# Two padding buffers in SBUF: where h, q and all that lies behind them begin

## The chip, the cores and the metric

One NeuronCore of a Trainium2 chip runs the program. The metric is the device time of one execution in microseconds (us). The kernel before takes 1744.16 us, the median of three runs (1744.08 to 1745.3).

## What is computed

One inference step of one encoder layer for two request groups that share weights: a prompt of 1024 tokens and eight streams of 16 tokens (1152 tokens in all, D = 1024 channels, all in float32).

```python
h = rmsnorm(x, g_pre_mix) * (1.0 + sc1) + sh1          # sc, sh, gt: from c @ w_ada
q, f, i, g, bg, cg, xv = jnp.split(h @ w_in, ...)       # seven blocks of 512 columns
o = gated linear recurrence over (q, f, i), 4 heads, state 128 x 128, in blocks
y_a = (rmsnorm(o, a_norm) * silu(g)) @ w_pa
y_b = (bg * causal_dwconv(cg * xv, width 3)) @ w_pb
ga, gb = jnp.split(jax.nn.sigmoid(h @ w_bgate), 2, axis=-1)
x = x + gt1 * rmsnorm((ga * y_a + gb * y_b) @ w_o, g_post_mix)
h = rmsnorm(x, g_pre_ffn) * (1.0 + sc2) + sh2
gate, val = jnp.split(h @ w_up, 2, axis=-1)             # 2 x 2816 columns
gate = causal_dwconv(gate, width 3)
x = x + gt2 * rmsnorm((silu(gate) * val) @ w_down, g_post_ffn)
```

It returns the new x of both groups and the new states of the recurrence and of both convolutions.

## The kernel before

Activations stand in SBUF with channels on the 128 partitions and tokens along the free dimension. The big products run on TensorE in float32r, an operand form of float32 in which one matmul of 128 x 128 weights and up to 512 columns is one instruction. To keep float32's precision each operand is split into a rounded half and a remainder, and each product is made in three passes (PASSES at L105: high x high, high x low, low x high). So buffers that matmuls read have a dimension of two halves and the type F32R: h, the modulated input ([128, 2, 8, 1152]); ws_halves, the streamed weights of the mixer; branch, the outputs of the two mixer branches; w_o_halves and w_o_ahead; wup_halves, wup_combined and h_combined of the up projection, which puts sums of blocks in the place of some block products. h_combined is used again in the down projection, for the hidden activations that come back from DRAM; there h holds the halves of w_down.

The stages, in order of time: the first 60 us load x, c and w_ada and make the first h; the input projection (method product of WeightStream, whose matmul is L185; the first ones at L678) with p_proj, p_levels_and_tokens and p_ring as outputs; the recurrence, from about 310 to 545 us, woven between products; the mixing loop from 545 to 840, in which h times w_bgate (p_levels_and_tokens) and branch times w_pa or w_pb (p_ring) take turns; w_o (L2505, L2524, output p_m) with transposes (L2516) until about 990; the up projection (L2558, L2578, output p_up) until 1466; the down projection (L2656, output p_down) until 1738. Matmuls of the mixer and the up projection have 384 moving columns (a third of the tokens), those of w_o and the down projection 512.

Each engine has its own list of instructions, written out by hand, and waits on semaphores. Loads and stores are issued by SyncE, a few by ScalarE. GpSimd, ScalarE and VectorE make the halves of weights and activations.

SBUF is laid out by sb (L95), which stacks tensors from the low end or, with side="right", from the high end down; closing an ExitStack gives the room back. Sizes per partition are rounded up to 32 bytes. On the left lie first the small constants (ident, ones, eps, param_cols, four of scale and shift, log_lower_bounds, new_conv, new_ffn), up to byte 8336, rounded to 8352. w_ada_first, 64 KB, begins there and is closed at once (L217, L218), so that its room is shared with what follows: a pad named before_h_is_aligned, h, middle, and from there the buffers of the stages. On the right lies q, and in front of it w_o_ahead, w_o_halves, and later in their place h_combined, wup_combined, wup_raw and gate_in.

In the kernel before, h begins at byte 8416 = 65 x 128 + 96 of each partition and q at 210912 = 1647 x 128 + 96 (the high end, 229344, is itself 96 past a multiple of 128). As nearly all sizes are multiples of 128, nearly every large buffer begins 96 bytes past a multiple of 128: also middle (82144), ws_raw, ws_halves, w_ada_slice, branch (144736), wup_halves, mlp_hidden, w_o_ahead, w_o_halves (145376), h_combined (174048), wup_combined, wup_raw. The exceptions: ident and ones (on a multiple), gates_by_k and conv_in (on a multiple, for they lie behind in_stream of 32 bytes), conv_in_samples (32 past), gate_in, new_conv (64 past), and w_ada_first (32 past).

```python
        wada_first = sb(before_h, "w_ada_first", [P, KD, 2 * D])
        before_h.close()
        sb(top, "before_h_is_aligned", [P, 12])
        h = sb(top, "h", [P, 2, KD, T], F32R)

        Q = sb(top, "q", [P, H, T], side="right")
        M = sb(top, "middle", [P, KD, T])
```

Of the kernel before, what the change touches and what calls it, by code (L numbers as in the profile page):

```python
# [20 lines left out]
P = 128  # L21
# [22 lines left out]
def build_trunk(nc, io):  # L44
# [26 lines left out]
    top = ExitStack()  # L71
    sems, kept, parts = {}, {}, [1]

    def sem(name):
        if name.startswith(("ws_", "late_")):
            if name not in kept:
                kept[name] = nc.alloc_semaphore(name)
            return kept[name]
        if name not in sems:
            sems[name] = nc.alloc_semaphore(f"{name}_part{parts[0]}")  # L80
        return sems[name]
# [13 lines left out]
    def sb(ctx, name, shape, dt=F32, side="left"):  # L95
        return ctx.enter_context(nc.sbuf_tensor(name, shape, dt, side=side))
# [100 lines left out]
    def groups(ps):  # L197
        return ps[:, :, 0:G]

    def by_group(ap):  # L200
        return ap.rearrange("p (g t) -> p g t", t=G)

    with top:
# [12 lines left out]
        before_h = ExitStack()  # L216
        wada_first = sb(before_h, "w_ada_first", [P, KD, 2 * D])  # L217
        before_h.close()  # L218
        sb(top, "before_h_is_aligned", [P, 12])
        h = sb(top, "h", [P, 2, KD, T], F32R)  # L220

        Q = sb(top, "q", [P, H, T], side="right")
        M = sb(top, "middle", [P, KD, T])

# [95 lines left out]
        with ctx:  # L320
# [5 lines left out]
            assert NPT == 2 * SLICES and ROUND == 2 * D  # L326
            xt = [wada[:, t // 2, t % 2 * D:(t % 2 + 1) * D] for t in range(NPT)] + [Q[:, 3, 0:D]]
            junk = sb(ctx, "squares", [P, D])
# [115 lines left out]
            def qfi_scalar(act):  # L444
# [38 lines left out]
                for i in range(2):  # L483
                    for n in range(2):
                        u, s, hd = i * 3, n, i * 2 + n
                        ws.arrived(act, u, s)
                        act.activation(by_group(Q[:, hd, :]), groups(ps[s]), ACT.Silu).then_inc(sem(f"qfi_pfree{s}"), 1)
                    act.preload_act_table_set("natural_log_exp_and_others")
# [257 lines left out]
        def heads(ap):  # L746
            return ap.rearrange("p (h t) -> p h t", h=H)

        def head(ap, hd):
            return ap[:, hd * P:(hd + 1) * P]  # L750
# [41 lines left out]
        def chunk_dve(dve, x, u, s, tok, levels, state_update, at_level):  # L792

            c = u * 2 + s
            L2, T1 = 2 * levels, levels + 1
            R_, K_, Q_ = R[:, s, :], Kc[:, s, :], Q[:, :, tok]
            dve.wait_ge(sem(x + "fin"), c * 2 + 1)
# [57 lines left out]
        def chunk_step(pe, x, u, s, tok, levels, step, inter, state_product):  # L855
# [10 lines left out]
            elif step == "diagonal":  # L866
                chunk_in(pe, x, u, s)
                pe.wait_ge(sem(x + "lnms"), c + 1)
                for hd in range(H):
                    last = pe.matmul(head(px, hd), head(Kc[:, s, :], hd), Q[:, hd, tok], start=True, stop=True)  # L870
                last.then_inc(sem(x + "diag"), 1)
# [239 lines left out]
        def tokens(c):  # L1111
            return slice(c * P, (c + 1) * P)
# [24 lines left out]
        def ring_sync(sp):  # L1137
            def load_prompt_chunk(c):
# [5 lines left out]
                for dst, src in ((RL[:, s, 0, :], kfv_scratch[1, :, :, tok]), (KQ[:, s, 0, :], kfv_scratch[0, :, :, tok]),  # L1144
                                 (KQ[:, s, 1, :], Q[:, :, tok]), (Vc[:, s, :], kfv_scratch[2, :, :, tok])):
                    sp.dma_start(heads(dst), src).then_inc(sem(f"p_in{s}"), 16)
# [124 lines left out]
        def ring_vector(dve):  # L1271
# [55 lines left out]
            def normed(c):  # L1327
                dve.wait_ge(sem("p_rs"), c + 1)
                dve.scalar_tensor_tensor(Q[:, :, tokens(c)], heads(po[:, :]), a_norm, heads(Kd[:, :]), ALU.mult, ALU.mult) \
                    .then_inc(sem("p_on"), 1)  # L1330
# [1385 lines left out]
```

## Time and profile before

| | |
|---|---|
| median of 3 runs | 1744.16 us |
| profiled execution | 1744.77 us, of which 1743.0 us span from the first to the last instruction |
| TensorE (PE) busy | 1702.2 us, 98% of the span |
| VectorE (DVE), GpSimd (POOL), ScalarE (ACT) busy | 852.8, 786.6, 577.7 us |
| moved by DMA | 214.60 MB, mean 123 GB/s |

A busy time is the union of an engine's instructions, so matmuls that overlap count once. The rows that follow in a later section name engine, source line, output tile and operands. A "mean ns" is the time of one instruction from its start to its modelled end. PEclk is the granted clock of TensorE as a share of 2.4 GHz.

### The profile page before, as it was taken

How to read it: one execution, taken by the hardware profiler on the slowest of the kernel's cores; microseconds unless marked ns; L12 is line 12 of the kernel's file. 1: busy time of each engine (PE TensorE's matmuls, PEld its weight loads, DVE VectorE, ACT ScalarE, POOL GpSimd, SP SyncE). 2: the span in 40 equal slices, each digit the busy share in tenths (PEclk: the TensorE clock that was granted, in tenths of full speed). 3: DMA queues.
4: the chain of work that ended last, by engine and by line, in shares of the span. 5: the costliest groups of instructions: out<-in, count | busy, mean ns of one | idle time of the engine just before them, and what ended most of it. 6: DMA issues, size and time to landing. Idle time of an engine off the chain costs nothing. (4 is left out here: it accounts for less than half of the span.)

```text
span 1743.0 us, 24387 instructions
## 1 busy us (share of the span) xinstructions
PE 1702.2 (98%) x9613; PEld 1600.1 (92%) x9613; DVE 852.8 (49%) x1036; ACT 577.7 (33%) x889; POOL 786.6 (45%) x441
## 2 busy tenths in 40 slices
PE   5999999999999999999899999999999999999998
PEld 2799998999999999999788999999999999888887
DVE  4520234767765111232335998888888886010101
ACT  3541411333333112000344534434444443342321
POOL 2522232111111333344354776666766665666561
PEclk9899999999999999999999999999999999999999
DMA  9465524122111111211322232233233237979570
GB/s 366 156 223 177 151 72 121 49 64 58 49 43 43 36 40 51 85 36 36 121 97 88 72 112 89 95 103 103 92 103 103 92 103 256 330 261 329 202 281 37
DMA packets 176595, 214.60 MB, mean 123 GB/s; under 512 B 7299, under 2 KB 150386, under 8 KB 173426
## 3 DMA queue, kind: packets, MB, share of 16 engines
q1 hardware_dynamic: 173474, 201.48, 34.3%
q10 hardware_dynamic: 3024, 11.80, 1.8%
q8 instruction: 65, 1.06, 0.3%
q14 instruction: 32, 0.26, 0.0%
HBM read 166.01 MB, written 45.14 MB: 121 GB/s over the span
## 5 line engine op out<-in xcount | busy, mean ns | idle before, releaser
L2578 PE MATMUL p_up<-h,wup_halves 128*128 128x384 f32 x1764 | 313.2, 334 | 1.0 <-POOL wup_halves L2032 0.7
L2578 PEld LDWEIGHTS p_up<-h,wup_halves 128*128 128x128 f32 x1764 | 306.3, 188 | 1.8 <-POOL wup_halves L2032 1.1
L2656 PE MATMUL p_down<-h,h_combined 128*128 128x512 f32 x1188 | 270.3, 389 | 0.7 <-ACT wup_raw L2246 0.4
L2656 PEld LDWEIGHTS p_down<-h,h_combined 128*128 128x128 f32 x1188 | 222.7, 188 | 47.6 <-POOL h L2074 1.5
L156 POOL TENSOR_TENSOR ws_halves<-ws_raw,ones 128x1024 fp32r<-128x1024 f32 (+1 forms) x48 | 78.2, 1628 | 371.3 <-PE p_levels_and_tokens L185 149.1
L185 PE MATMUL p_ring<-h,ws_halves 128*128 128x384 f32 x1152 | 228.6, 346 | 1.1 <-ACT middle L974 1.1
L2037 POOL TENSOR_TENSOR wup_combined<-middle,wup_combined 128x512 fp32r<-128x512 f32 x84 | 167.0, 1994 | 109.1 <-ACT wup_combined L2152 108.1
L185 PE MATMUL p_levels_and_tokens<-h,ws_halves 128*128 128x384 f32 x1152 | 202.6, 334 | 0.0
L185 PEld LDWEIGHTS p_ring<-h,ws_halves 128*128 128x128 f32 x1152 | 197.7, 189 | 5.0 <-issue 3.8
L185 PEld LDWEIGHTS p_levels_and_tokens<-h,ws_halves 128*128 128x128 f32 x1152 | 200.0, 188 | 0.5 <-issue 0.5
L2074 POOL TENSOR_TENSOR h<-middle,h 128x1024 fp32r<-128x1024 f32 x66 | 159.0, 2423 | 87.8 <-ACT h L2234 87.7
L2578 PE MATMUL p_up<-h_combined,wup_combined 128*128 128x384 f32 x756 | 137.9, 334 | 0.2 <-DVE q L2405 0.2
L2032 POOL TENSOR_TENSOR wup_halves<-wup_raw,wup_halves 128x512 fp32r<-128x512 f32 x84 | 118.2, 1429 | 33.4 <-ACT wup_halves L2145 33.4
L2578 PEld LDWEIGHTS p_up<-h_combined,wup_combined 128*128 128x128 f32 x756 | 131.6, 188 | 0.5 <-issue 0.5
L185 PEld LDWEIGHTS p_proj<-h,ws_halves 128*128 128x128 f32 x720 | 124.5, 188 | 7.5 <-issue 7.5
L185 PE MATMUL p_proj<-h,ws_halves 128*128 128x384 f32 x720 | 127.6, 336 | 0.0
L171 POOL TENSOR_TENSOR ws_halves<-ws_raw,ws_halves 128x1024 fp32r<-128x1024 f32 (+1 forms) x12 | 28.9, 2405 | 201.8 <-ACT ws_halves L166 201.8
L2234 ACT ACTIVATE h<-middle 128x1024 fp32r<-128x1024 f32 x66 | 69.2, 1058 | 149.6 <-PE p_down L2656 108.7
L2485 DVE TENSOR_TENSOR q<-p_down,q 128x512 f32<-128x512 f32 x8 | 5.5, 688 | 226.0 <-PE p_down L2656 226.0
L2145 ACT ACTIVATE wup_halves<-wup_raw 128x512 fp32r<-128x512 f32 x84 | 52.9, 632 | 155.8 <-PE p_up L2578 155.8
L185 PE MATMUL p_ring<-branch,ws_halves 128*128 128x384 f32 x576 | 104.0, 338 | 0.0
L159 POOL TENSOR_TENSOR ws_halves<-ws_raw,ws_halves 128x1024 fp32r<-128x1024 f32 (+1 forms) x48 | 99.9, 2082 | 3.8
(291 smaller groups left out, 2354.7 us busy)
## 6 DMA issues: line engine op xcount, KB each, us to landing
middle<-w_down SPq DMA_DIRECT2D x66, 512.0 KB, 3.9
hidden_scratch<-mlp_hidden SPq DMA_DIRECT2D x44, 576.0 KB, 2.8
h_combined<-hidden_scratch SPq DMA_DIRECT2D x66, 384.0 KB, 5.2
wup_raw<-w_up SPq DMA_DIRECT2D x42, 512.0 KB, 3.9
w_ada_slice<-w_ada SPq DMA_DIRECT2D x16, 1024.0 KB, 7.5
ws_raw<-w_in SPq DMA_DIRECT2D x28, 512.0 KB, 4.2
w_ada_first<-w_ada SPq DMA_DIRECT2D x8, 1024.0 KB, 17.7
ws_raw<-w_bgate SPq DMA_DIRECT2D x16, 512.0 KB, 4.1
```

What stands on the lines that cost most here:

```text
L156: pool.tensor_tensor(hi, raw, ones[:, 0:1].unsqueeze(1).to_broadcast([P, k, P]), ALU.mult) \
L159: pool.tensor_tensor(lo, raw, f32(hi), ALU.subtract).then_inc(sem(self.name + "_lo"), 1)
L171: pool.tensor_tensor(self.halves[:, s, 1, :k * P], self.raw[:, s, :k * P], f32(self.halves[:, s, 0, :k * P]), ALU.subtract).then_inc(sem(s ...
L185: last = pe.matmul(out[:, 0:G], self.halves[:, s, a, kt * P:(kt + 1) * P], moving[:, b, kt, g * G:(g + 1) * G], start=(j == 0 and kt == 0) ...
L2032: pool.tensor_tensor(wa[:, a, 1, :], wup_raw[:, a // 2, a % 2 * HK * P:(a % 2 + 1) * HK * P], f32(wa[:, a, 0, :]), ALU.subtract).then_inc( ...
L2037: pool.tensor_tensor(as_blocks(wsum[:, n, 1, :]), S_full[n], f32(as_blocks(wsum[:, n, 0, :])), ALU.subtract) \
L2074: pool.tensor_tensor(slot[:, 1], wd_raw[q % 4].rearrange("p (a n) -> p a n", a=2), f32(slot[:, 0]), ALU.subtract).then_inc(sem("wd_lo"), 1)
L2145: act.activation(wa[:, a, 0, :], wup_raw[:, n, a % 2 * HK * P:(a % 2 + 1) * HK * P], ACT.Copy) \
L2234: act.activation(wd_slot(q)[:, 0], wd_raw[q % 4].rearrange("p (a n) -> p a n", a=2), ACT.Copy) \
L2485: dve.tensor_tensor(part(gated[t % 2], 1), out_slot(t)[:, 1, :], part(gate[t // NPT], 1), ALU.mult) \
L2578: last = pe.matmul(pu[:, bank, 0:G], weights[:, a, kt * P:(kt + 1) * P], moving[:, b, kt, :], start=(opens and j == 0 and kt == 0), stop=( ...
L2656: last = pe.matmul(out_slot(t)[:, half, :], hidden[:, a, tile * P:(tile + 1) * P], weights[:, b, half, :], start=(f == 0 and j == 0), stop ...
```

## The change

The left pad grows from 12 to 20 floats, and a pad of 24 floats is put at the high end of SBUF, ahead of q. Nothing is ever read from or written to either.

```diff
-        sb(top, "before_h_is_aligned", [P, 12])
+        sb(top, "before_h_is_aligned", [P, 20])
         h = sb(top, "h", [P, 2, KD, T], F32R)
 
+        sb(top, "behind_q_is_aligned", [P, 24], side="right")
         Q = sb(top, "q", [P, H, T], side="right")
         M = sb(top, "middle", [P, KD, T])
```

The left pad takes 96 bytes in place of 64, so h begins at 8448 = 66 x 128, and everything behind it on the left moves up by 32 bytes. The right pad takes 96 bytes, so q begins at 210816 = 1647 x 128, and everything in front of it on the right moves down by 96. The large buffers named above then begin at multiples of 128. Behind in_stream, gates_by_k and conv_in are 32 past one and conv_in_samples 64; gate_in is 96 past. The small constants and w_ada_first stay where they were. Instructions, semaphores and DMAs are the same, apart from addresses.

## Rows read from the trace of the kernel before

**Rows 1.** The page, busy times of the engines over the span
```profile
span 1743.0 us, 24387 instructions
PE 1702.2 (98%) x9613; PEld 1600.1 (92%) x9613; DVE 852.8 (49%) x1036; ACT 577.7 (33%) x889; POOL 786.6 (45%) x441
```

**Rows 2.** Windows by stage; columns: stretch, us, busy by engine, PEclk, DMA share, GB/s
```profile
0.00:60.00 60.00, 38.37 (x204) 24.35 (x205) 34.18 (x58) 32.25 (x68) 14.83 (x31) 0.86 0.88 330
545.00:840.00 295.00, 295.00 (x1694) 295.00 (x1693) 67.34 (x66) 42.49 (x35) 105.85 (x63) 1.00 0.15 45
1015.00:1466.00 451.00, 450.85 (x2592) 450.88 (x2593) 374.99 (x412) 182.25 (x312) 297.95 (x174) 1.00 0.31 107
1466.00:1738.00 272.00, 270.78 (x1196) 223.29 (x1194) 29.65 (x33) 89.84 (x133) 154.64 (x65) 1.00 0.69 246
1490.00:1520.00 30.00, 30.00 (x134) 24.85 (x133) 0.00 (x0) 6.73 (x7) 18.16 (x9) 1.00 0.99 342
```

**Rows 3.** Groups by form, matmuls: count, busy us, mean ns, idle before and releaser
```profile
L2578 PE MATMUL p_up<-h,wup_halves 128*128 128x384 f32 x1764 | 313.2, 334 | 1.0 <-POOL wup_halves L2032 0.7 <-ACT q L2155 0.3
L185 PE MATMUL p_ring<-h,ws_halves 128*128 128x384 f32 x1152 | 228.6, 346 | 1.1 <-ACT middle L974 1.1
...
L2558 PE MATMUL p_up<-h,wup_halves 128*128 128x384 f32 x144 | 25.5, 335 | 0.0
...
L2656 PE MATMUL p_down<-h,h_combined 128*128 128x512 f32 x1188 | 270.3, 389 | 0.7 <-ACT wup_raw L2246 0.4 <-PE p_down L2656 0.3
...
L2524 PE MATMUL p_m<-w_o_ahead,h 128*128 128x512 f32 x24 | 8.1, 512 | 4.8 <-PEq L88 4.8
```

**Rows 4.** Timeline of PE, runs at full clock: start, length in us, count
```profile
615.40 12.64 PE L185 MATMUL p_levels_and_tokens<-h,ws_halves 128*128 128x384 f32 x72
627.88 6.50 PE L185 MATMUL p_ring<-branch,ws_halves 128*128 128x384 f32 x36
...
1099.82 4.49 PE L2578 MATMUL p_up<-h,wup_halves 128*128 128x384 f32 x25
...
1489.72 10.59 PE L2656 MATMUL p_down<-h,h_combined 128*128 128x512 f32 x46
```

**Rows 5.** PE at half clock: window, then timelines that begin later and later
```profile
1015.50:1018.50 3.00, 3.00 (x11) 0.50 0.23 69
...
1015.79 3.07 PE L2578 MATMUL p_up<-h,wup_combined 128*128 128x384 f32 x9
...
1017.71 1.15 PE L2578 MATMUL p_up<-h,wup_combined 128*128 128x384 f32 x3
```

**Rows 6.** Timeline of PE, transposes and plain float32 matmuls, with one group by form
```profile
881.42 1.04 PE L2516 MATMUL p_x1T<-ident,q 128*128 128x128 f32 x8
...
334.15 1.02 PE L1513 MATMUL p_shared<-k_q_decayed,ones 128*128 128x512 f32 x2
...
L2516 PE MATMUL p_x1T<-ident,q 128*128 128x128 f32 x72 | 9.2, 272 | 0.0
...
L1513 PE MATMUL p_shared<-k_q_decayed,ones 128*128 128x512 f32 x16 | 8.2, 590 | 0.0
```

**Rows 7.** Groups by form, weight loads of the last transposes
```profile
L2675 PEld LDWEIGHTS p_down<-ident,new_ffn 128*44 128x44 f32 x1 | 0.1, 102 | 0.0
L2675 PEld LDWEIGHTS p_down<-ident,new_conv 128*8 128x8 f32 x1 | 0.1, 87 | 0.0
```

**Rows 8.** Instructions on conv_out: count, ns min/median/max, first and last start
```profile
L268 DVE SCALAR_TENSOR_TENSOR conv_out<-conv_in,conv_taps,conv_out x8: 1271/1278/1284, 344.7 to 537.8; 128x1024 f32<-128x1024 f32 x8
```

## The prediction

> **What bounds the kernel now.** Read the page's busy times first: TensorE (PE) is busy 1702.2 of 1743.0 us, and nobody else comes near [rows 1]. Then the table of windows by stage, which says whether that holds everywhere [rows 2]: in the first 60 us PE works 38.4 us and the DMA share is 0.88; from 545 on every stage is PE without a gap (295.0 of 295.0, 450.9 of 451.0, 270.8 of 272.0). The others keep room: VectorE 375 and GpSimd 298 of 451 us in the up projection. So outside the start the time is the number of matmuls times their spacing, and a change that alters no instruction can matter only through that spacing, or through the 40.8 us that PE isn't busy.
>
> The groups by form give the number [rows 3]. The two big float32r shapes are 384 columns (nine groups from x1764 down to x144: 1764+1152+1152+756+720+576+252+144+144 = 6660) and 512 columns (five groups from x1188 down to x24: 1188+252+84+72+24 = 1620), 8280 together. Their "mean ns" (334, 389) is a latency: matmuls overlap. The spacing comes from the timeline, as (length of a run less the last latency) / (count - 1) [rows 4]:
> - 72 matmuls of 384 columns in 12.64 us: (12.64 - 0.334)/71 = 173.3 ns; 25 of p_up in 4.49: 173.2
> - 46 of 512 columns in 10.59 us: (10.59 - 0.389)/45 = 226.7 ns
> - 36 that read branch in 6.50 us: (6.50 - 0.337)/35 = 176.1 ns
>
> At 2.4 GHz 384 columns are 160.0 ns and 512 are 213.3. Both shapes pay the same 13.3 ns on top: 32 columns' time, and 32 float32 are 128 bytes. Where the granted clock is 0.50 (1.2 GHz) the extra is gone [rows 5]: six matmuls lie between 1015.79 (nine left) and 1017.71 (three left), 320 ns each, which is 384/1.2 exactly. So the 13.3 ns is no gap of the array itself, which would have doubled; it shows only when operands are wanted at one float32 per 2.4 GHz clock. Where float32 operands pass at half that rate, there is almost none either [rows 6]: eight transposes in 1.04 us are (1.04 - 0.272)/7 = 110 ns, and two matmuls of 512 columns in 1.02 us stand 1.02 - 0.590 = 0.43 us apart, against 106.7 and 426.7 for two clocks a column: 1.5 to 3 ns on top. That looks like a bound on fetching from SBUF.
>
> **The change part by part.** It adds two names and no instruction, wait or DMA. The left pad grows from 48 to 80 bytes; in steps of 32 that is 64 to 96, so h moves from byte 8416 to 8448, and all that lies behind it on the left by +32. The right pad of 96 bytes moves q from 210912 to 210816, and all in front of it by -96. Before, h, middle, ws_halves, branch, q, w_o_halves, h_combined and wup_halves all begin 96 bytes past a multiple of 128; after, all begin on one. The slices that matmuls read are 512, 1536 or 2048 bytes long at steps that are multiples of 128, so every operand of the 8280 moves from "96 past" to "on". A few small ones (conv_in, gates_by_k, gate_in) end up off.
>
> Price of the spacing. No row shows a float32r matmul on a multiple of 128, so I bound it.
> - Best: SBUF is fetched in blocks of 128 bytes. 1536 bytes from "96 past" touch 13 blocks, on a multiple 12; 2048 bytes touch 17 and 16. At 13.33 ns a block that is 173.3 and 226.7, the two spacings measured. Aligned it is 160.0 and 213.3: 13.3 saved per matmul, 110 us in all.
> - No gain: the 13.3 ns is a start-up per matmul in the fetch, the same at any address. It fits rows 4 to 6 as well.
> - Loss: rows 4 show one pair of buffers (branch, ws_halves) at 176.1, 2.8 ns slower with nothing to wait for; other addresses could make more pairs like it.
>
> Against blocks speak the weight loads of the last transposes [rows 7]: 8 columns take 87 ns and 44 take 102, which is 15 ns for 36 columns (0.42 each, one per clock), although the 44 begin 96 past a multiple and touch three blocks, the 8 only one; two more blocks would be 26.7 ns. It is a single load with an idle port ahead of it, which may hide them. VectorE also shows nothing: the convolution reads conv_in at +4 and +8 bytes from a multiple of 128 in 1271 to 1284 ns, no step between them [rows 8]. For blocks speaks that the two spacings are 13/12 and 17/16 of the ideal to 0.1 ns.
>
> I take the block reading, but leave the 2.2 ns that rows 6 show where fetch isn't the limit: 160 + 2.2 = 162.2, so 11.1 saved per matmul. Weight loads allow it: pairs of load and matmul already follow each other every 110 ns [rows 6]. I count 8000 of the 8280: the 144 of L678 run in the start, where DMA sets the pace, and I leave out about as many again for half clock and for changes of operand type (p_ring's mean of 346 against 334 shows them [rows 3]). 8000 x 11.1 = 88.8 us.
>
> What is late next. In the up projection 2592 matmuls would need 451 - 29 = 422 us, with VectorE at 375 (89%) and GpSimd at 298 (71%): covered. In the down projection DMA is the neighbour: share 0.99 from 1490 to 1520 [rows 2]; 30 us that wanted to shrink by 5% can't, 1.5 us, and I take 2 for the stage. Sum against the profiled execution: 1744.8 - 88.8 + 2 = 1658.0 us. (That execution is 1743.0 of span and 1.8 around it; the median of the runs, 1744.2, is 0.6 less, which I neglect.)
>
> The Trainium skill speaks against this: "SBUF — State Buffer", section "Specifications (TRN2)", gives SBUF lines of 16 bytes, with two hits on a line enough for full bandwidth. 96 and 0 are both multiples of 16, so by that rule nothing would change and the sum would be 1744.8; that is rival C. The DVE rows agree with it, the 13.3 ns is not explained by it.
>
> **Rivals.**
> - B, smaller blocks: with 64 bytes 96 is also off, and one block is 16 columns, 6.7 ns. 8000 x 6.7 = 53 us: 1691. Against: it leaves 6.7 of the 13.3 unexplained.
> - C, a fixed start-up per matmul: spacings stay at 173.3 and 226.7, 1744.8, give or take 3. For it: the weight loads and VectorE above.
> - D, slower: the branch pattern spreads. Matmuls whose two operands lie on opposite sides (p_down and p_m, 1620, and the 252 of p_up that take h with wup_combined) get a new distance between them, 128 bytes less, while those of one side keep it. If that makes the two read streams meet as in branch, 1872 x 2.8 = 5.2 us: 1750; if the offset itself does it, all but the 576 pay, 7704 x 2.8 = 22: 1766. It decides from 1250 matmuls on (3.5 us). Against: branch and h have the same offset and only one of them shows it, so the offset isn't the cause there.
> - E, a small gain elsewhere: DMAs or GpSimd get a little quicker and only PE's waits shrink. At most 40.8 us of them [rows 1], most of it in the start; a fifth, 8 us: 1737. The weights of the first loads (w_ada_first) do not move, which caps it.
>
> On E the Trainium skill ("DMA: Bandwidth & Descriptors", "How a descriptor splits into AXI transactions") says that a descriptor off a 256-byte boundary fetches useless bytes; the left side moves from 224 past such a boundary onto one. No row here shows it, and the sum doesn't use it.
>
> **How the numbers follow.** My forecast A 0.40, B 0.10, C 0.28, D 0.12, E 0.10. A's own range is 1635 (all 8280 x 13.3) to 1676 (a further 18 us given back to VectorE and DMA). What this kernel's runs can tell from no change is about 0.2%, 3.5 us. Faster: A + B + E = 0.60; within: C = 0.28; slower: D = 0.12. A range of 1636 to 1748 leaves out D and the edge of A, some 0.15.
>
> **What would show it.** Right: the 72-matmul runs of the mixing loop shorten from 12.64 to about 11.85 us, p_down's 46 from 10.59 to 10.1, the half-clock spacing stays at 320, latencies of 334 and 389 shrink little or by the same 11. The up projection falls to about 422 us. If only the 512-column spacing or only one operand's side changes, blocks matter for one of the two read streams and the sum is cut accordingly. Wrong: spacings unchanged (C), 166.7 (B), 176 in p_down (D). If the spacing falls but the time doesn't, VectorE in the up projection or the loads of the down projection have become the limit, and PE shows idle time released by them.

## The result, and the profile after

The kernel after takes 1752.34 us (median of four runs, 1751.82 to 1754.95), the kernel before 1744.12 beside it (four runs, 1740.07 to 1745.3). The ratio is 1.0054, interval 1.0035 to 1.0073 (6 to 13 us): slower by about 8 us, where the forecast was 86 us faster. The profiled execution is the slowest of the four, 1754.95 us with a span of 1753.2, so 10.2 us more span than before; the readings below account for those 10.2.

The page of the kernel after, span and busy times:

```profile
span 1753.2 us, 24387 instructions
PE 1713.6 (98%) x9613; PEld 1602.9 (91%) x9613; DVE 850.1 (48%) x1036; ACT 577.6 (33%) x889; POOL 782.4 (45%) x441
```

Against [rows 1]: the same instructions, PE busy 11.4 us longer, and 39.6 us not busy where it was 40.8. No engine made PE wait longer; the matmuls themselves take longer. Which ones, the groups by form say (count, busy us, mean ns, idle before), first of the kernel after, then those of the kernel before that [rows 3] doesn't have:

```profile
L2579 PE MATMUL p_up<-h,wup_halves 128*128 128x384 f32 x1764 | 314.4, 335 | 1.0 <-POOL wup_halves L2033 0.7 <-ACT q L2156 0.3
L2657 PE MATMUL p_down<-h,h_combined 128*128 128x512 f32 x1188 | 277.3, 395 | 0.7 <-ACT wup_raw L2247 0.4 <-PE p_down L2657 0.3
L185 PE MATMUL p_ring<-h,ws_halves 128*128 128x384 f32 x1152 | 228.4, 346 | 1.1 <-ACT middle L975 1.1
...
L185 PE MATMUL p_ring<-branch,ws_halves 128*128 128x384 f32 x576 | 104.0, 338 | 0.0
L2506 PE MATMUL p_m<-w_o_halves,h 128*128 128x512 f32 x252 | 66.0, 397 | 0.0
...
L2579 PE MATMUL p_up<-h,wup_combined 128*128 128x384 f32 x252 | 48.5, 341 | 2.0 <-ACT q L2156 2.0
...
L2506 PE MATMUL p_m<-w_o_ahead,h 128*128 128x512 f32 x84 | 26.3, 394 | 0.0
...
L2525 PE MATMUL p_m<-w_o_halves,h 128*128 128x512 f32 x72 | 17.0, 395 | 0.0
```

```profile
L185 PE MATMUL p_ring<-branch,ws_halves 128*128 128x384 f32 x576 | 104.0, 338 | 0.0
L2505 PE MATMUL p_m<-w_o_halves,h 128*128 128x512 f32 x252 | 64.6, 392 | 0.0
...
L2578 PE MATMUL p_up<-h,wup_combined 128*128 128x384 f32 x252 | 48.7, 342 | 1.9 <-ACT q L2155 1.9
...
L2505 PE MATMUL p_m<-w_o_ahead,h 128*128 128x512 f32 x84 | 25.9, 390 | 0.0
...
L2524 PE MATMUL p_m<-w_o_halves,h 128*128 128x512 f32 x72 | 16.5, 389 | 0.0
```

p_down stands out: 270.3 [rows 3] has become 277.3, with the same 0.7 us of idle time. The three p_m groups shown were 64.6, 25.9 and 16.5; they gain 2.3. Groups whose operands both lie on the left (p_ring, the big p_up group) stay within 1.2 us of before. The 252 that take h with wup_combined can't be read here: before, a dozen of them ran at half clock [rows 5], after, four, and the rest of that half-clock stretch fell on the big p_up group, about 1.0 of whose 1.2 us it makes. The timeline of PE in the kernel after gives the spacings (start, length in us, count; compare [rows 4]):

```profile
614.97 12.64 PE L185 MATMUL p_levels_and_tokens<-h,ws_halves 128*128 128x384 f32 x72
627.45 6.50 PE L185 MATMUL p_ring<-branch,ws_halves 128*128 128x384 f32 x36
...
1106.66 4.32 PE L2579 MATMUL p_up<-h_combined,wup_combined 128*128 128x384 f32 x24
1110.82 2.28 PE L2579 MATMUL p_up<-h,wup_combined 128*128 128x384 f32 x12
...
1489.75 10.43 PE L2657 MATMUL p_down<-h,h_combined 128*128 128x512 f32 x44
```

The 72 take 12.64 us, to the digit what they took 96 bytes past a multiple of 128: 173.3 ns still. p_down: (10.43 - 0.395)/43 = 233.4 where it was 226.7. The 12 of p_up that take h with wup_combined: (2.28 - 0.341)/11 = 176.3, while their neighbours, whose operands share a side, keep (4.32 - 0.335)/23 = 173.3.

Windows of the kernel after (us, busy by engine, PEclk, DMA share, GB/s):

```profile
545.00:840.00 295.00, 295.00 (x1695) 295.00 (x1694) 67.36 (x66) 42.07 (x34) 106.37 (x63) 1.00 0.15 45
1469.00:1748.00 279.00, 278.01 (x1197) 224.18 (x1195) 29.91 (x33) 89.66 (x133) 155.31 (x65) 1.00 0.67 240
1491.00:1521.00 30.00, 30.00 (x130) 24.14 (x129) 0.00 (x0) 7.75 (x8) 20.44 (x10) 1.00 0.95 348
```

The mixing loop is what it was [rows 2]: 1695 matmuls in 295 us. The down projection is full too (278.01 of 279.00 busy, granted clock 1.00), but 30 us hold 130 matmuls instead of 134, at a DMA share that has fallen from 0.99 to 0.95. By stage, from first matmul to first matmul of the next: w_o +2.7 us, up projection +1.0, down projection +7.0, start -0.4; unrounded they make the 10.2.

So the slow groups are those with one operand on each side of SBUF. Written as the address of the moving operand less that of the weights, modulo 256 bytes: before, all pairs stood at 0, but for branch with ws_halves at 128 (a buffer of 1152 bytes, 4.5 times 256, lies in between). After, the left has moved by +32 and the right by -96, so every pair across the sides stands at 128; pairs on one side keep their distance, branch its 128. **Theory T**: this distance sets the spacing, the position itself does nothing. **Rivals**: R, being on a multiple of 128 is what costs (on the right side, say); M, something else that moved, such as transfers or GpSimd.

### The profile page after: what moved, and what is told of

Read it like the earlier page. It is cut to its first block and busy times, and to the rows that moved or that the text cites. A ratio compares the mean times of both kernels' runs of the same rounds, so it can differ in the third digit from the quotient of the medians.

```text
span 1753.2 us, 24387 instructions
## 1 busy us (share of the span) xinstructions
PE 1713.6 (98%) x9613; PEld 1602.9 (91%) x9613; DVE 850.1 (48%) x1036; ACT 577.6 (33%) x889; POOL 782.4 (45%) x441
## 5 line engine op out<-in xcount | busy, mean ns | idle before, releaser
L2657 PE MATMUL p_down<-h,h_combined 128*128 128x512 f32 x1188 | 277.3, 395 | 0.7 <-ACT wup_raw L2247 0.4
L2038 POOL TENSOR_TENSOR wup_combined<-middle,wup_combined 128x512 fp32r<-128x512 f32 x84 | 162.2, 1933 | 111.6 <-ACT wup_combined L2153 110.9
L185 PE MATMUL p_ring<-branch,ws_halves 128*128 128x384 f32 x576 | 104.0, 338 | 0.0
```

The source lines that it names most:

```text
L185: last = pe.matmul(out[:, 0:G], self.halves[:, s, a, kt * P:(kt + 1) * P], moving[:, b, kt, g * G:(g + 1) * G], start=(j == 0 and kt == 0) ...
L2038: pool.tensor_tensor(as_blocks(wsum[:, n, 1, :]), S_full[n], f32(as_blocks(wsum[:, n, 0, :])), ALU.subtract) \
L2657: last = pe.matmul(out_slot(t)[:, half, :], hidden[:, a, tile * P:(tile + 1) * P], weights[:, b, half, :], start=(f == 0 and j == 0), stop ...
```

## The experiments

Diffs are against the kernel before. Ratios are to runs of it on the same chip.

**1. Both sides on multiples of 128, distance kept at a multiple of 256.**

```diff
-        sb(top, "before_h_is_aligned", [P, 12])
+        sb(top, "before_h_is_aligned", [P, 20])
 ...
+        sb(top, "behind_q_is_aligned", [P, 56], side="right")
```

> Left pad as in the change (20 floats), right pad 56 floats (224 bytes) in place of 24: h, ws_halves, wup_halves and on the right q, w_o_halves, h_combined, wup_combined all begin on multiples of 128, as in the change, but left and right buffers now lie a multiple of 256 bytes apart, as in the kernel before (in the change 128 more). Theory T (the distance of a matmul's two SBUF operands decides: free at a multiple of 256, dear at 128 more): as the kernel before, 1744 us within 3, p_down's busy time 270.3, p_m's four groups 115.1 in sum. Rival R (beginning on a multiple of 128 is itself what costs, on the right side or on both): as the change, about 1752 us, p_down 277. Rival M (something else of the down projection, as its transfers, got slower with the new addresses): also near 1752.

1742.07 us (11 runs, 1740.81 to 1744.88) against 1743.66: ratio 0.9992, interval 0.9983 to 1.0001. The groups by form of this kernel:

```profile
L2657 PE MATMUL p_down<-h,h_combined 128*128 128x512 f32 x1188 | 270.3, 389 | 0.7 <-ACT wup_raw L2247 0.4 <-PE p_down L2657 0.3
...
L2506 PE MATMUL p_m<-w_o_halves,h 128*128 128x512 f32 x252 | 64.5, 391 | 0.0
```

Everything begins on a multiple of 128, as in the kernel after, and p_down and p_m are back at 270.3 and 64.5. R falls. So does the gain that the forecast wanted: the medians are 1.6 us apart, and the interval includes no gain at all.

**2. The reverse: everything 96 past a multiple of 128, as before, but the right side moved by 128.**

```diff
+        sb(top, "behind_q_is_aligned", [P, 32], side="right")
```

> The kernel before with a right pad of 32 floats (128 bytes) and nothing else: all large buffers stay 96 past a multiple of 128, only left and right are 128 bytes nearer. Theory T: as slow as the change, about 1752 us, p_down's busy time about 277, p_m's groups about 117.8, p_up on h with wup_combined with spacings of 175 to 181 ns; the left-left groups stay at 173.3. Rival R (beginning on a multiple of 128 costs): as the kernel before, 1744 us. Rival M: no clear forecast, as the addresses are new, but not on multiples of 128.

1753.43 us (1752.68 to 1754.97), ratio 1.0055, interval 1.0041 to 1.0069: the whole loss without a single buffer on a new offset from 128. In its groups by form:

```profile
L2657 PE MATMUL p_down<-h,h_combined 128*128 128x512 f32 x1188 | 276.9, 395 | 0.7 <-ACT wup_raw L2247 0.4 <-PE p_down L2657 0.3
...
L2506 PE MATMUL p_m<-w_o_halves,h 128*128 128x512 f32 x252 | 65.9, 397 | 0.0
...
L2579 PE MATMUL p_up<-h,wup_combined 128*128 128x384 f32 x252 | 47.9, 338 | 1.9 <-ACT q L2156 1.9
```

With experiment 1 this is a crossed pair: distance 0 is quick on and off the multiple, distance 128 slow on and off it. None of the 252 of p_up ran at half clock here, and they take 47.9 us; at distance 0, also without half clock, they take 47.2 (experiment 7). Against M stands that PE waits no longer, 0.7 us ahead of p_down in all of them; whether something that works beside PE slows its matmuls at these addresses is left to experiment 3, in which nothing does.

**3. The price of each distance by itself.** A tail of matmuls behind the kernel's end, nothing else running beside them, all operands in h: 28 to a group, one group to a distance, 29 groups, each followed by one matmul of 64 columns that parts them.

```diff
+            def group(pe, n, cols, at, off):
+                for i in range(28):
+                    pe.matmul(pt[:, n % 8, 0:cols], weights_row[:, off + i * P:off + (i + 1) * P],
+                              moving_row[:, i * P + off + at:i * P + off + at + cols], start=True, stop=True)
 ...
+                    for cols, at, off in ([(512, 8 * d, 0) for d in range(17)]
+                                           + [(512, 1, 0), (512, 4, 0), (512, 28, 0)]
+                                           + [(512, 0, o) for o in (8, 16, 24)]
+                                           + [(cols, at, 0) for cols in (384, 256, 128) for at in (0, 32)]):
+                        group(pe, n, cols, at, off)
```

> The kernel before, and after its end, behind a barrier, 33 groups of 28 float32r matmuls on h, each closed by one matmul of 64 columns; their output is not read. Groups 1 to 17: 512 columns, the moving operand begins 0, 32, ..., 512 bytes farther than in the first group while the weights stay; groups 18 to 20: 4, 16 and 112 bytes farther; 21 to 23: both operands 32, 64, 96 bytes farther; 24 to 29 in pairs: 384, 256 and 128 columns at a distance of 0 and of 128. Theory T: spacing 226.7 ns at 0, 256 and 512, several ns more at 128 and 384, the other distances unknown; 226.7 in groups 21 to 23. Rival R: flat over the distance, a change only in groups 21 to 23. The forecast's block reading (13.3 ns for a block of 128 bytes more) would show 213 to 216 where the moving operand begins on a multiple of 128, that is at a distance of 32, 160, ...; a fixed start-up per matmul shows 13.3 on top of 160.0 and 106.7 for 384 and 256 columns too, at any distance.

(29 groups ran, not the 33 that the expectation counts.)

From the timeline of PE in the tail (start, length in us, count); the rows shown are distance 128, 160, 256, 384, 512, then both operands moved by 32 bytes, then 384 columns at distance 0 and at 128:

```profile
1772.15 6.75 PE L2690 MATMUL p_probe<-h 128*128 128x512 f32 x28
...
1778.77 6.80 PE L2690 MATMUL p_probe<-h 128*128 128x512 f32 x28
...
1798.72 6.60 PE L2690 MATMUL p_probe<-h 128*128 128x512 f32 x28
...
1825.02 6.75 PE L2690 MATMUL p_probe<-h 128*128 128x512 f32 x28
...
1851.58 6.60 PE L2690 MATMUL p_probe<-h 128*128 128x512 f32 x28
...
1877.95 6.61 PE L2690 MATMUL p_probe<-h 128*128 128x512 f32 x28
...
1897.43 5.10 PE L2690 MATMUL p_probe<-h 128*128 128x384 f32 x28
...
1902.40 5.17 PE L2690 MATMUL p_probe<-h 128*128 128x384 f32 x28
```

128 against 256 is 0.15 us over 27 steps, 5.6 ns each, and the lengths come back with a period of 256. The first few matmuls of a group are slower while the pattern sets in, so the spacings below are means over the last 22 starts of each group (over a few starts fewer they come out up to 0.3 ns otherwise; the first group, at distance 0, began at half clock and is left out):

| distance, bytes | 256, 512 | 32 | 64 | 96 | 128 | 160 | 192 | 224 | 4 | 16 | 112 |
|---|---|---|---|---|---|---|---|---|---|---|---|
| ns for 512 columns | 226.7 | 233.4 | 228.9 | 233.6 | 232.4 | 234.3 | 233.2 | 233.1 | 236.5 | 231.4 | 231.1 |

Moving both operands by 32 or 64 bytes gives 226.7, and so does 96 once the pattern has set in, after the first ten matmuls: position costs nothing, distance does. 384 columns: 173.3 at 0, 176.0 at 128. 256 columns: 119.8 and 120.0. 128 columns: 111.6 and 111.8. The price at 128 thus shrinks with the columns: 5.7, 2.6, 0.3, 0.1 ns, the last two hardly to be told from nothing. The groups write to eight buffers in turn (n % 8), so in the first 17 the buffer goes along with the distance; the groups with both operands moved use the buffers that distances 128, 160 and 192 had, and are quick. The granted clock was 1.00 from the second group to the end, and no other engine worked:

```profile
1752.00:1921.00 169.00, 169.00 (x816) 141.90 (x814) 0.00 (x0) 0.00 (x0) 0.00 (x0) 1.00 0.00 1
```

**4. The pair that was slow before the change: branch moved by 128.**

```diff
+        sb(mix_bufs, "ahead_of_branch", [P, 32])
```

> The kernel before with a pad of 32 floats (128 bytes) ahead of branch: branch and ws_halves, which lie 128 past a multiple of 256 apart, then lie a multiple of 256 apart. Theory T: the 576 matmuls on branch go from 176.1 to 173.3 ns, their busy time from 104.0 to about 102.4 us, the whole by about 1.6 us or 0.1%, at the edge of what can be told. Rival R and rival M: branch stays at 176.1 and 104.0, as it begins 96 past a multiple of 128 before and after.

1739.32 us (8 runs, 1738.44 to 1739.92), ratio 0.9973, interval 0.9963 to 0.9984. Its group, and a run of 36 of it in the timeline:

```profile
L185 PE MATMUL p_ring<-branch,ws_halves 128*128 128x384 f32 x576 | 102.4, 334 | 0.0
...
626.47 6.40 PE L185 MATMUL p_ring<-branch,ws_halves 128*128 128x384 f32 x36
```

(6.40 - 0.334)/35 = 173.3, and the group falls from 104.0 to 102.4, the 1.6 us expected. The total fell by 4.3, though, and by 4.9 between the spans of the profiled executions (1743.0 and 1738.1). Of these 4.9, 2.6 lie ahead of w_o, branch's 1.6 among them; 0.8 lie in w_o and 1.5 in the up projection, where no pair changed but PE ran for less time at half clock. The granted clock from 840 to 850 us, where w_o begins, is 0.73 before and 0.83 here, from 1010 to 1020 us 0.83 and 1.00. At the latter place, in the kernel before, PE waits for q at 1015 us and then runs at half clock for a while [rows 5], and in this one the same wait is followed by full clock. The two kernels around that point, before first:

```profile
1015.15 3.88 PE L2578 MATMUL p_up<-h,wup_combined 128*128 128x384 f32 x12 [1.94 <-ACT q L2155]
```

```profile
1011.77 2.34 PE L2579 MATMUL p_up<-h,wup_combined 128*128 128x384 f32 x12 [1.94 <-ACT q L2156]
```

The wait is 1.94 us in both; 12 matmuls take 3.88 us or 2.34. Why the fall was spared isn't shown. That the wait came earlier is not enough: experiment 2 comes to the same wait later, and runs its 12, from 1017.83 us on, in 2.35 us at a granted clock of 1.00. So only the 1.6 counts as explained by the distance.

**5 and 6. Each half of the change alone.** The left pad alone puts p_down at distance 32 and p_m at 224, the right pad alone at 96 and 160.

```diff
-        sb(top, "before_h_is_aligned", [P, 12])
+        sb(top, "before_h_is_aligned", [P, 20])
```

> The left half of the change alone: left pad 20 floats, no pad on the right. h, ws_halves, wup_halves begin on multiples of 128, the right side stays 96 past one. The distances of operands on opposite sides are then 32 past a multiple of 256 (p_down and p_up's h with wup_combined, moving less weights) and 224 (p_m). Theory T with the curve of the probe (28 matmuls in 6.78 us at 32 and 6.77 at 224, against 6.60 at 256, so 6.7 and 6.3 ns a matmul): p_down +1188 x 6.7 = 8.0 us, p_m +432 x 6.3 = 2.7, the 252 of p_up one more: 1755.5, slower than the change itself (1752), p_down's busy time 278.3. Rival R (beginning on a multiple of 128 costs, on the right): 1744. A rival T2, by which only a distance of 128 costs: 1744.

1755.9 us (1755.48 to 1757.05), ratio 1.007, interval 1.0054 to 1.0085.

```diff
+        sb(top, "behind_q_is_aligned", [P, 24], side="right")
```

> The right half of the change alone: a right pad of 24 floats, left pad 12. Distances 96 past a multiple of 256 (p_down, p_up's h with wup_combined) and 160 (p_m). Theory T with the curve of the probe (6.78 us at 96, 6.80 at 160, so 6.7 and 7.4 ns): p_down +8.0, p_m +3.2, p_up one more: 1756; so each half alone costs more than both together, which no sum of two separate costs gives. Rival R (a right side on multiples of 128 costs): 1752 as the change. T2 (only a distance of 128 costs): 1744.

1755.6 us (1751.99 to 1757.93), ratio 1.0073, interval 1.0058 to 1.0088. p_down by form, the left half and then the right half:

```profile
L2656 PE MATMUL p_down<-h,h_combined 128*128 128x512 f32 x1188 | 278.0, 395 | 0.7 <-ACT wup_raw L2246 0.4 <-PE p_down L2656 0.3
```

```profile
L2657 PE MATMUL p_down<-h,h_combined 128*128 128x512 f32 x1188 | 278.1, 396 | 0.7 <-ACT wup_raw L2247 0.4 <-PE p_down L2657 0.3
```

The probe's prices were 6.7 (distance 32) and 6.9 (96): 1188 of them are 8.0 and 8.2 us, measured 7.7 and 7.8. So the parts don't add up to the whole (each loses about 12 us, both together 8), because what counts is their difference. That is what a cause in the distance must do, and no cause in either side's position would.

p_down isn't all of it. By stage the left half lost 2.8 us in w_o, 2.2 in the up projection and 7.7 in the down projection (start -0.4). The 2.2 don't come from the pairs whose distance changed: the runs of 12 that take h with wup_combined, now at distance 32, take 2.24 us as before, 173.3 ns each. The loss falls on runs whose operands share a side, at distance 0 as ever: where the weights change from one side to the other (wup_halves to wup_combined or back), the first few matmuls of the new run take up to 185 ns, where before each takes 173 or 174. Before, then the left half:

```profile
L2578 PE MATMUL p_up<-h_combined,wup_combined 128*128 128x384 f32 x756 | 137.9, 334 | 0.2 <-DVE q L2405 0.2
```

```profile
L2578 PE MATMUL p_up<-h_combined,wup_combined 128*128 128x384 f32 x756 | 139.0, 336 | 0.2 <-DVE q L2405 0.2
```

So the run before counts too, which theory T as stated doesn't have, and the probe's prices for 512 columns don't carry over to 384. No run tests this by itself.

**7. Every pair at distance 0, everything on multiples of 128.** Experiments 1 and 4 together:

```diff
-        sb(top, "before_h_is_aligned", [P, 12])
+        sb(top, "before_h_is_aligned", [P, 20])
 ...
+        sb(top, "behind_q_is_aligned", [P, 56], side="right")
 ...
+        sb(mix_bufs, "ahead_of_branch", [P, 32])
```

> Left pad 20, right pad 56 floats and a pad of 32 floats ahead of branch: everything big on multiples of 128, and every pair of float32r operands a multiple of 256 apart, branch with ws_halves included. Theory T: the two settings of the earlier runs together, as fast as the kernel before with the branch pad alone (1739.3): 1738 to 1740; p_down 270.3, branch 102.4. If beginning on a multiple of 128 had a worth of its own beside the distances, it would be below 1738.

1738.6 us (11 runs, 1737.47 to 1740.62), ratio 0.9973, interval 0.9964 to 0.9982: quicker than both kernels, and no different from experiment 4, which leaves everything 96 past a multiple. Its groups by form:

```profile
L2658 PE MATMUL p_down<-h,h_combined 128*128 128x512 f32 x1188 | 270.3, 389 | 0.7 <-ACT wup_raw L2248 0.4 <-PE p_down L2658 0.3
...
L185 PE MATMUL p_ring<-branch,ws_halves 128*128 128x384 f32 x576 | 102.4, 334 | 0.0
L2580 PE MATMUL p_up<-h,wup_combined 128*128 128x384 f32 x252 | 47.2, 334 | 1.9 <-ACT q L2157 1.9
```

**8. What the 13.3 ns are that the forecast wanted to save.** One thought was that each weight load takes fetches away from the matmul beside it (theory S): then narrower weights should take less. A tail as in experiment 3, with the weights' columns changed (19 groups):

```diff
+                    for cols, width, at, step in ([(512, 128, 0, P)]
+                                                   + [(512, width, at, P) for at in (0, 32) for width in (128, 96, 64, 32)]
+                                                   + [(384, width, at, P) for at in (0, 32) for width in (128, 64, 32)]
+                                                   + [(512, 128, at, 0) for at in (0, 32)]
+                                                   + [(512, 128, at, P) for at in (2048, 2048 + 32)]):
+                        group(pe, n, cols, width, at, step)
```

> As the probe of distances, 19 groups of 28 float32r matmuls after the end of the kernel before: one to warm up; then 512 columns with weights of 128, 96, 64 and 32 columns at a distance of 0, the same at 128; 384 columns with weights of 128, 64 and 32 columns at 0 and at 128; 512 columns with one and the same weights in all 28, at 0 and 128; 512 columns at a distance of 8192 and 8192 + 128 bytes. Output not read. What is asked is what the 13.3 ns on top of the columns is. Theory S (the loading of the next weights takes its turns from the moving stream): it shrinks with the width, 13.3, 10.0, 6.7, 3.3 ns, so 226.7, 223.3, 220.0, 216.7 at a distance of 0; and the price of a bad distance shrinks too. Theory F (a fixed start-up of each matmul): 226.7 at every width. Under both 8192 is as good as 0. Same weights each time: as with changing ones.

From its timeline: 512 columns at distance 0 with 128 and with 32 columns of weights, at 128 with 128 and with 32, then 384 columns at 0 with 128 and with 32:

```profile
1751.48 6.62 PE L2690 MATMUL p_probe<-h 128*128 128x512 f32 x28
...
1771.00 6.65 PE L2690 MATMUL p_probe<-h 128*32 128x512 f32 x28
...
1777.53 6.75 PE L2690 MATMUL p_probe<-h 128*128 128x512 f32 x28
...
1797.24 6.62 PE L2690 MATMUL p_probe<-h 128*32 128x512 f32 x28
...
1803.73 5.13 PE L2690 MATMUL p_probe<-h 128*128 128x384 f32 x28
...
1813.63 5.01 PE L2690 MATMUL p_probe<-h 128*32 128x384 f32 x28
```

Steady spacings (last 22 starts again): 384 columns at distance 0 are 173.8, 173.3 and 173.3 with 128, 64 and 32 columns of weights (the first sets in late and is 173.4 over its last 20), so a quarter of the weights saves none of the 13.3: S falls. At 128 they are 175.9, 175.0 and 173.3: there the extra price does shrink with the weights, and is gone at 32. For 512 columns the picture is mixed (at 0: 226.7, 230.1, 230.0, 231.6 for 128, 96, 64, 32; at 128: 232.4, 231.5, 231.1, 230.9): narrow weights lose the good spacing at 0, which I can't explain. The same weights loaded again and again, and operands 8192 bytes apart, give the known 226.7 at 0, and at 128 more 233.6 where it was 232.4; those 1.2 ns I can't explain either.

## Why the prediction was wrong, point by point

**What bounds the kernel: right.** The time is the number of matmuls times their spacing; the change altered spacings and nothing else, and the loss came where no engine waits.

**"I take the block reading": the step that failed.** It made 88.8 us of saving out of a spacing that didn't move: 173.3 ns on a multiple of 128 as 96 past it, in the kernel after, in experiments 1 and 7, and 226.7 in the groups of experiment 3 in which both operands moved by 32, 64 and 96. The support, 13/12 and 17/16 of the ideal, was a coincidence of two numbers with one fixed 13.3 ns: two shapes that both pay the same 13.3 can't tell a block more from a cost per matmul, since one block is 13.3 by the choice of 128. Both "against" rows, the weight loads [rows 7] and the convolution [rows 8], said so, and I talked the first away with an idle port. The 13.3 ns remain: the probe's 256 columns take 119.8, 13.1 over 106.7, which blocks from "96 past" would also give (9/8); only moving the address could part the two, and it did. They are the "no gain" bound of the prediction, a cost per matmul that is the same on and off a multiple of 128, and don't depend on the weights' width at 384 columns; their cause is open. (The 2.2 ns that the sum left standing were low as well: the two rows worked out there give about 3.)

**Rival D: the right mechanism, at 0.12.** It named the place (p_down, p_m, 252 of p_up), the reason (operands on opposite sides get a distance 128 bytes less) and the sign. Its price of 2.8 ns came from branch, with 384 columns; at 512 columns the same distance costs 5.7. With the probe's prices: 1188 x 5.7 = 6.8 us for p_down (measured 7.0), 432 x 5.7 = 2.5 for p_m (2.7 by stage), 252 x 2.6 = 0.7 for p_up (0.7 between experiments 7 and 2); 10.0 of the 10.2 us of span. Its other branch ("the offset itself does it", 1766) falls with experiment 1. The row that should have raised its chance stood in [rows 4]: of the pairs listed there, branch with ws_halves is the only one at an odd multiple of 128, and p_down the only one with an operand on each side of SBUF, so the only one whose distance the diff changes. Working out the distances for all pairs took addresses only, and wasn't done.

**C, a fixed start-up:** right for the 6408 matmuls whose operands keep their distance, but it took "unchanged" for all. The Trainium skill's "SBUF — State Buffer", section "Specifications (TRN2)", whose 16-byte lines spoke for C, agrees with the runs as to position (96 and 0 are alike, experiments 1 and 7) and says nothing of distance, where experiment 3 has 6.7 ns for a shift of 32 bytes.

**E and the covers** (VectorE, GpSimd, the loads of the down projection) were never tested, as no stage became shorter; the DMA share there fell with the slower matmuls.

**The test that I named** ("wrong: spacings unchanged (C), 176 in p_down (D)") read the trace rightly in kind: 173.3 in the mixing loop, and the D pattern in p_down, at 233.4. Its 176 was the figure for 384 columns; for p_down's 512 the price of 2.8 would have meant 229.5.

**Open:** which part of SBUF or of PE's fetch has a period of 256 bytes; why 64 bytes of distance cost only 2.2 ns and 32 or 96 cost 6.7 and more; whether the weights that count are a matmul's own or those that load beside it (in nearly all of these runs both stand at the same distance modulo 256); and the 2.7 us that experiments 4 and 7 gain beyond branch's 1.6, of which experiment 4's stages put most down to less time at half clock, without saying why.

## What to carry to other kernels

Where TensorE is the bound, work out for every pair of operands the address of the moving one less that of the weights, modulo 256 bytes, before and after an edit of the layout; float32r matmuls of 512 columns were quickest at 0 of all distances tried, those of 384 quicker at 0 than at 128, and a pad that moves one side alone changes every pair across the sides. A spacing that fits a neat fraction is no mechanism: ask what a second model gives for the same rows, and look for the one quantity (here the address, not the shape) in which they differ. A tail of a few dozen matmuls behind the kernel prices such a question to a few tenths of a nanosecond, which whole runs, with 0.2% between them, can't.

## What the runs showed of the hardware that was not expected

- The spacing of float32r matmuls depends on the distance between the two operands with a period of 256 bytes: 226.7 ns at 0, 228.9 at 64, 231 to 237 at the other distances tried (512 columns). The Trainium skill ("TensorE: Matmul & The Clock Gate", section "Step-by-step: what each phase is for") gives PE two independent read ports, so that a weight load takes no read bandwidth from the matmul beside it; the 226.7 against 232.4 ns of experiment 3 says that the two streams aren't independent of each other's addresses.
- At full clock such a matmul costs its columns and about 13.3 ns, for 256, 384 and 512 columns alike at distance 0; 128 columns, with a weight load for each, take 111.6.
- The half-clock stretch after the wait of 1.94 us at 1015 us is there in the kernel before and not in experiment 4, which comes to the same wait 3.4 us earlier, nor in experiment 2, which comes to it 2.7 us later (wait 1.92 us).
